# Routing tile by tile, a block table in three parts, and low weight parts that wait for the first gather's issue

### What does this kernel compute?

```python
def moe_ffn(h, router_w, router_b, w1, b1, w2, b2):
    ...
    logits = (hf @ router_w + router_b).astype(jnp.float32)
    top_vals, top_idx = lax.top_k(logits, TOP_K)
    gates = jax.nn.softmax(top_vals, axis=-1)
    ...
    sizes = jnp.bincount(e_flat, length=N_EXPERTS)
    padded = ((sizes + EXPERT_BLOCK - 1) // EXPERT_BLOCK) * EXPERT_BLOCK
    pad_end = jnp.cumsum(padded)
    pad_start = pad_end - padded
    ...
    dest = pad_start[e_sorted] + jnp.arange(A) - grp_start[e_sorted]
    ...
    block_expert = jnp.minimum(
        jnp.searchsorted(pad_end, jnp.arange(n_blk) * EXPERT_BLOCK, side='right'), N_EXPERTS - 1)
    ...
    ys = lax.map(expert_block, (xs, block_expert)).reshape(P, D)
    y_assign = ys[dest] * g_sorted[:, None].astype(ys.dtype)
    out = jax.ops.segment_sum(y_assign, tok_sorted, num_segments=N)
```

### Which lines change?

Routing becomes `route(t)`, called for tile 0 inside the loop over the projections, just ahead of the wait for tile 3's projection, and for tiles 1, 2 and 3 behind the loop; the logits of a tile go to bank `t % 2`, and each tile signals by itself. TensorE sums counts and ranks of tiles 0, 1 and 2 before it waits for tile 3's membership. The number of blocks comes from one comparison with four thresholds and one reduction. The block table is made in three parts: blocks 0 to 7 before `v_tables`, 8 to 27 behind the first one-hot, and 28 to 47 behind the first gather's issue. Positions and normalised gates are made behind `v_tables` instead of ahead of it. The first gather signals `g_first` when GpSimd has issued it; the first three low weight parts wait for that, and the third comes behind the low part of the gathered rows.

```diff
@@ -55,7 +55,9 @@
-C_N = C_EPS + 1
+C_THR = C_EPS + 1
+C_N = C_THR + S // P
+FIRST_BLKS = 8
@@ -80,6 +82,7 @@
+    c[:, C_THR:C_THR + S // P] = P * np.arange(S // P)
@@ -188,14 +191,16 @@
         hotT = view(36, S).rearrange("p (t q) -> p t q", t=NT)
         fin_y = [(w1_slots[:, 4:6, :], w1_slots[:, 6:8, :], w2_slots[:, 0:2, :], w2_slots[:, 2:4, :])[t] for t in range(NT)]
-        routing = view(50, 1024)
+        routing = view(34, 1024)
         lg = routing[:, 0:NT * NE].rearrange("p (t e) -> p t e", t=NT)
         memb = routing[:, 128:256].rearrange("p (t e) -> p t e", t=NT)
         pos = view(63, 128).rearrange("p (t e) -> p t e", t=NT)
-        eq4, tmp4 = (view(46 + 2 * i, NT * NE * TOPK).rearrange("p (t e k) -> p t e k", t=NT, e=NE) for i in range(2))
+        eq4 = sb("eq4", [P, NT, NE, TOPK])
+        tmp4 = view(46, NT * NE * TOPK).rearrange("p (t e k) -> p t e k", t=NT, e=NE)
+        nblk4 = view(46, NE * NT).rearrange("p (e b) -> p e b", e=NE)
         v8 = routing[:, 640:672].rearrange("p (t k) -> p t k", t=NT)
         i8 = routing[:, 672:704].bitcast(U32).rearrange("p (t k) -> p t k", t=NT)
         i8f = routing[:, 704:736].rearrange("p (t k) -> p t k", t=NT)
@@ -203,7 +208,7 @@
         gsum = routing[:, 752:756]
         cnt = routing[:, 768:800]
         nblk = routing[:, 800:832]
-        bend = routing[:, 832:864]
+        bend = view(51, NE)
         bstart = routing[:, 864:896]
         slot_no = arena[:, 63 * 256 + 128:64 * 256]
         vtab = view(55, NT * NE * 4).rearrange("p (t e c) -> p t e c", t=NT, c=4)
@@ -214,7 +219,7 @@
         gcol = sb("gcol", [P, MAXBLK])
         cur_out = sb("cur_out", [P, 1], U32)
         cur_tok = sb("cur_tok", [P, 1], U32)
-        cmp_be = view(0, MAXBLK * NE).rearrange("p (b e) -> p b e", b=MAXBLK)
+        cmp_be = view(48, 20 * NE).rearrange("p (b e) -> p b e", b=20)
         ps = ctx.enter_context(nc.psum_tensor("ps", [P, 8, 512], F32))
...
@@ -476,9 +481,13 @@
             pool.wait_ge(s["g_bf"], 4)
             nc.gpsimd.tensor_tensor(b_f32[64:96, :], b_f32[64:96, :], b_bf[64:96, :], ALU.subtract).then_inc(s["g_bf"], 1)
 
-            def gather(g):
+            def gather(g, first=False):
                 pool.wait_ge(b_idx, g + 1)
                 pool.sem_inc(b_issued, 1)
+                if first:
+                    pool.indirect_dma_start(xg, None, h2_d, bass.IndirectOffsetOnAxis(ap=cur_tok[:], axis=0), bounds_check=S - 1,
+                                            oob_is_err=False, engine_sem=s["g_first"]).then_inc(b_gat, 16)
+                    return
                 pool.indirect_dma_start(xg, None, h2_d, bass.IndirectOffsetOnAxis(ap=cur_tok[:], axis=0),
                                         bounds_check=S - 1, oob_is_err=False).then_inc(b_gat, 16)
 
@@ -506,7 +515,7 @@
             nc.gpsimd.memset(xg, 0.0).then_inc(g_xg, 1)
             pool.wait_ge(g_xg, 1)
-            gather(0)
+            gather(0, first=True)
             pool.wait_ge(b_gat, 16)
             step(0, sca=False)
             step(1, sca=False)
@@ -693,7 +702,7 @@
                 if 1 <= t < NT - 1:
                     h2T_evac(t - 1)
             h2T_evac(NT - 1)
-            act.wait_ge(s["v_gexp"], 1)
+            act.wait_ge(s["v_gexp"], NT)
             nc.scalar.activation(gk[:], gk[:], ACT.Exp).then_inc(s["a_gexp"], 1)
@@ -786,6 +795,7 @@
             high_x(0)
             step(0, last_y=False, tail=False, off=1, begin=NRING)
             step(1, last_y=False)
+            act.wait_ge(s["v_blocks"], 1)
             with act.Fori(2, last_b + 1) as g:
                 step(g)
             load_w2(last_b, expert(last_b))
@@ -1003,7 +1013,35 @@
             V.tensor_tensor(gate2, g2row, ps[:, 2:4, :].rearrange("p b n -> p (b n)"), ALU.add).then_inc(s["c_mod12"], 1)
             dve.wait_ge(l_x1, 16)
 
+            every = [P, NE, TOPK]
+            asg = cst[:, C_ASG:C_ASG + NT * TOPK].rearrange("p (t k) -> p t k", t=NT)
+            tab_r, tab_g = vtab[:, :, :, 0], vtab[:, :, :, 2]
+
+            def route(t):
+
+                dve.wait_ge(s["m_lg"], t + 1)
+                V.tensor_tensor(lg[:, t, :], ps[:, t % 2, NE * t:NE * t + NE], rb_sb[:], ALU.add).then_inc(s["v_lg"], 1)
+                dve.wait_ge(s["v_lg"], t + 1)
+                link(V.max(v8[:, t, :], lg[:, t, :]))
+                link(V.max_index(i8[:, t, :], v8[:, t, :], lg[:, t, :]))
+                link(V.tensor_copy(i8f[:, t, :], i8[:, t, :]))
+                link(V.tensor_tensor(eq4[:, t, :, :], cst[:, C_IOE:C_IOE + NE, None].to_broadcast(every),
+                                     i8f[:, t, None, 0:TOPK].to_broadcast(every), ALU.is_equal))
+                V.tensor_reduce(memb[:, t, :], eq4[:, t, :, :], AX.X, ALU.add).then_inc(s["v_memb"], 1)
+                V.tensor_tensor(gk[:, t, :], v8[:, t, 0:TOPK], v8[:, t, 0:1].to_broadcast([P, TOPK]),
+                                ALU.subtract).then_inc(s["v_gexp"], 1)
+                link(V.tensor_tensor(tmp4[:, t, :, :], eq4[:, t, :, :], asg[:, t, None, :].to_broadcast(every), ALU.mult))
+                link(V.tensor_reduce(tab_r[:, t, :], tmp4[:, t, :, :], AX.X, ALU.add))
+                dve.wait_ge(s["v_memb"], t + 1)
+                V.scalar_tensor_tensor(tab_r[:, t, :], memb[:, t, :], -float(EMPTY), tab_r[:, t, :], ALU.mult, ALU.add)
+                link(V.tensor_scalar(vtab[:, t, :, 1], memb[:, t, :], cst[:, C_TOK + t:C_TOK + t + 1], None, ALU.mult))
+
             for t in range(NT):
+                if t == NT - 1:
+                    V.memset(vtab[:, :, :, 3], 0.0)
+                    link(V.tensor_copy(slot_no, cst[:, C_SLOT:C_SLOT + P]))
+                    dve.wait_ge(s["c_mod12"], 3)
+                    route(0)
                 if t + 1 < NT:
                     mixT_evac(t + 1)
                 dve.wait_ge(s["m_out"], 2 * t + 2)
@@ -1021,58 +1059,43 @@
                 link(V.scalar_tensor_tensor(h2, x1[:, t, :], st[:, 132 + t:133 + t], gs2_row, ALU.mult, ALU.mult))
                 V.tensor_tensor(h2, h2, sh2_row, ALU.add).then_inc(s["v_h2"], 1)
 
-            dve.wait_ge(s["m_lg"], 1)
-            link(V.tensor_tensor(lg, ps[:, 0, 0:NT * NE].rearrange("p (t e) -> p t e", t=NT),
-                                 rb_sb[:, None, :].to_broadcast([P, NT, NE]), ALU.add))
-            for t in range(NT):
-                link(V.max(v8[:, t, :], lg[:, t, :]))
-                link(V.max_index(i8[:, t, :], v8[:, t, :], lg[:, t, :]))
-            link(V.tensor_copy(i8f, i8))
-            every = [P, NT, NE, TOPK]
-            link(V.tensor_tensor(eq4, cst[:, None, C_IOE:C_IOE + NE, None].to_broadcast(every),
-                                 i8f[:, :, None, 0:TOPK].to_broadcast(every), ALU.is_equal))
-            V.tensor_reduce(memb, eq4, AX.X, ALU.add).then_inc(s["v_memb"], 1)
-            V.tensor_tensor(gk, v8[:, :, 0:TOPK], v8[:, :, 0:1].to_broadcast([P, NT, TOPK]), ALU.subtract).then_inc(s["v_gexp"], 1)
-            asg = cst[:, C_ASG:C_ASG + NT * TOPK].rearrange("p (t k) -> p t k", t=NT)
-            tab_r, tab_g = vtab[:, :, :, 0], vtab[:, :, :, 2]
-            link(V.tensor_tensor(tmp4, eq4, asg[:, :, None, :].to_broadcast(every), ALU.mult))
-            link(V.tensor_reduce(tab_r, tmp4, AX.X, ALU.add))
-            dve.wait_ge(s["v_memb"], 1)
-            link(V.scalar_tensor_tensor(tab_r, memb, -float(EMPTY), tab_r, ALU.mult, ALU.add))
-            link(V.tensor_tensor(vtab[:, :, :, 1], memb, cst[:, C_TOK:C_TOK + NT, None].to_broadcast([P, NT, NE]), ALU.mult))
-            V.memset(vtab[:, :, :, 3], 0.0)
+            for t in range(1, NT):
+                route(t)
+
+            dve.wait_ge(s["m_cnt"], 1)
+            link(V.tensor_tensor(nblk4, ps[:, 2, 0:NE, None].to_broadcast([P, NE, NT]),
+                                 cst[:, None, C_THR:C_THR + NT].to_broadcast([P, NE, NT]), ALU.is_gt))
+            link(V.tensor_reduce(nblk, nblk4, AX.X, ALU.add))
+            link(V.tensor_tensor_scan(bend, cst[:, C_ONES:C_ONES + NE], nblk, 0.0, ALU.mult, ALU.add))
+            link(V.tensor_tensor(bstart, bend, nblk, ALU.subtract))
+            link(V.tensor_scalar(bstart, bstart, float(P), 1.0, ALU.mult, ALU.add))
+
+            def block_experts(lo, hi):
+                n = hi - lo
+                link(V.tensor_tensor(cmp_be[:, 0:n, :], bend[:, None, :].to_broadcast([P, n, NE]),
+                                     cst[:, C_IOB + lo:C_IOB + hi, None].to_broadcast([P, n, NE]), ALU.is_le))
+                link(V.tensor_reduce(egf[:, lo:hi], cmp_be[:, 0:n, :], AX.X, ALU.add))
+                link(V.tensor_scalar(egf[:, lo:hi], egf[:, lo:hi], float(NE - 1), None, ALU.min))
+                return V.tensor_copy(egi[:, lo:hi], egf[:, lo:hi])
+
+            block_experts(0, FIRST_BLKS)
+            V.tensor_copy(bendi[:, 0:NE], bend)
+            V.tensor_scalar(bendi[:, NE:NE + 1], bend[:, NE - 1:NE], 1.0, None, ALU.subtract)
```

(85 more changed lines are left out.)

### Where does the old version spend its time?

The page is one execution under the profiler, slowest core; times in us unless marked ns, Lnnn a source line. Parts: engine busy times, 40 slices in busy tenths (PEclk is TensorE's granted clock), DMA queues, the critical chain, the costliest instruction groups (busy, mean ns, idle before and its releaser), DMA issues.

```text
span 1696.3 us, 22572 instructions
## 1 busy us (share of the span) xinstructions
PE 1529.5 (90%) x6943; PEld 1215.0 (72%) x6944; DVE 1417.4 (84%) x1129; ACT 1060.1 (62%) x849; POOL 254.3 (15%) x151
## 2 busy tenths in 40 slices
PE   1990799837999999999999999999999999999992
PEld 1560357735888888888888888888888888888871
DVE  4199555664998999999999999999999989999987
ACT  1350374324677777777777777777777777777761
POOL 1293234210010000010000001000001000000103
PEclk9995897957999999999999999999999999999997
DMA  9873013174788887388888788888889885778864
GB/s 339 336 255 107 1 75 103 39 302 187 279 366 363 362 365 324 150 358 369 357 360 343 317 362 364 368 360 365 341 343 372 365 369 228 307 320 355 353 229 199
DMA packets 80050, 494.21 MB, mean 291 GB/s; under 512 B 13714, under 2 KB 14454, under 8 KB 26172
## 3 DMA queue, kind: packets, MB, share of 16 engines
q1 hardware_dynamic: 48908, 331.15, 47.7%
q10 hardware_dynamic: 19008, 138.42, 20.4%
q0 software_dynamic: 12112, 24.37, 4.2%
HBM read 489.15 MB, written 25.44 MB: 303 GB/s over the span
## 4 chain that ended last, share of the span: by engine, by line
PE 85%; DVE 11%; DMA 2%; issue 1%; SPq 1%; ACT 1%; DVEq 0%; ACTq 0%; POOLq 0%
PE ps L1538 30%; PE ps L1567 22%; PE ps L1541 15%; DVE arena L866 5%; PE ps L1294 3%; PE ps L1532 2%; PE ps L1521 2%; PE ps L1514 2%; PE ps L1413 2%; PE ps L1291 2%; PE ps L1504 2%; DMA w_slots<-in_w_mod 1%; PE ps L1557 1%; DMA arena<-h_scratch,cur_tok 1%; DVE arena L838 1%
## 5 line engine op out<-in xcount | busy, mean ns | idle before, releaser
L735 ACT ACTIVATE w_ring<-w_slots 128x2048 fp32r<-128x2048 f32 x272 | 521.6, 1919 | 262.9 <-PE ps L1541 172.6
L1102 DVE TENSOR_TENSOR w_ring<-w_slots,w_ring 128x2048 fp32r<-128x2048 f32 x272 | 616.6, 2287 | 77.7 <-ACT w_ring L735 73.6
L1538 PE MATMUL ps<-w_ring,xT 128*128 128x512 f32 x2176 | 556.7, 398 | 0.0
L1538 PEld LDWEIGHTS ps<-w_ring,xT 128*128 128x128 f32 x2176 | 406.4, 189 | 86.0 <-issue 0.6
L1567 PE MATMUL ps<-w_ring,aT 128*128 128x512 f32 x1632 | 384.6, 395 | 0.0
L1567 PEld LDWEIGHTS ps<-w_ring,aT 128*128 128x128 f32 x1632 | 308.0, 189 | 67.3 <-issue 0.3
L1108 DVE TENSOR_TENSOR w_ring<-w_slots,w_ring 128x2048 fp32r<-128x2048 f32 x136 | 308.2, 2286 | 25.7 <-ACT w_ring L739 25.7
L739 ACT ACTIVATE w_ring<-w_slots 128x2048 fp32r<-128x2048 f32 x136 | 261.1, 1922 | 63.9 <-PE ps L1541 53.8
L1541 PE MATMUL ps<-w_ring,xT 128*128 128x512 f32 x1088 | 293.0, 391 | 0.0
L1541 PEld LDWEIGHTS ps<-w_ring,xT 128*128 128x128 f32 x1088 | 205.4, 189 | 44.3
L488 POOL DMA_INDIRECT ys_scratch<-arena,cur_out x33 | 64.2, 1946 | 904.2 <-ACT arena L730 904.2
(11 more groups left out here) (255 smaller groups left out, 1297.8 us busy)
## 6 DMA issues: line engine op xcount, KB each, us to landing
w_slots<-in_exp_w SPq DMA_DIRECT2D x260, 1024.0 KB, 10.0
w_slots<-in_exp_w ACTq DMA_DIRECT2D x132, 1024.0 KB, 7.3
w_slots<-in_w_mod SPq DMA_DIRECT2D x16, 1024.0 KB, 18.8
w_slots<-in_w_in SPq DMA_DIRECT2D x8, 1024.0 KB, 21.0
w_slots<-in_w_mod SPq DMA_DIRECT2D x16, 512.0 KB, 4.8
w_slots<-ys_scratch SPq DMA_DIRECT2D x4, 2048.0 KB, 11.0
w_slots<-in_w_out SPq DMA_DIRECT2D x4, 1024.0 KB, 5.0
arena<-in_x SPq DMA_DIRECT2D x1, 2048.0 KB, 15.2
```

The lines of the kernel that those rows point to most:

```text
L735: nc.scalar.activation(w_ring[:, (k + off) % NRING, HI, :], w1_slots[:, k, :], ACT.Copy).then_inc(h_w1, 1)
L1102: V.tensor_tensor(w_ring[:, r, LO, :], w1_slots[:, k, :], w_ring[:, r, HI, :].bitcast(F32), ALU.subtract).then_inc(d_w1, 1)
L1538: T.matmul(ps[:, n, :], xT[:, x, k, :], w_ring[:, r, HI, 512 * n:512 * n + 512], start=False, stop=False)
```

### What were the times without the change?

| what | value |
|---|---|
| median of 3 runs | 1696.5 us (1695.39 to 1698.95) |
| profiled execution: its time, its span | 1698.12 us, 1696.3 us |
| busy share of the span | TensorE 90%, VectorE 84%, ScalarE 62%, GpSimd 15% |
| chain of work that ended last, by engine | TensorE 85%, VectorE 11%, DMA 2% |
| TensorE busy from 351 to 368, 380 to 387, 424 to 460 us | 6.53 of 17, 0.00 of 7, 36.00 of 36 us |
| granted TensorE clock there, share of full speed | 0.50, 0.50, 0.94 |
| HBM over the span | 303 GB/s |

### Faster or slower?

The kernel now needs 0.67% less time.

The changed kernel took 1685.84 us (median of 4 runs, 1685.00 to 1687.64), the kernel before 1697.72 us in the runs beside it (1695.39 to 1700.03). The ratio is 0.9933, 95% interval 0.9917 to 0.9948, or 11.9 us less. The forecast was 1683.4 us, with a range of 1680 to 1688.

What follows compares the result with a forecast made beforehand. The prediction took VectorE's serial routing chain, then TensorE nearly to the end, as the bound. Its terms, -10 + 2.7 - 5.8 = -13.1 us, gave 1683.4 us, range 1680 to 1688.

Steps and rivals of the forecast that it cites:

- What bounds the kernel there, and that an earlier start shifts everything behind it: Before the first gather everyone waits for one serial VectorE chain, 351.38 to 367.38; behind the gathered rows TensorE sets the chain.
- Tiles 0, 1 and 2 are routed in VectorE's idle time at no cost: Before the router's last product: routing these tiles, about 3 us each, fits VectorE's idle stretches of 8.83 and 6.80 us.
- Behind the last logits 6 us remain of 16, a gain of 10: Behind 351.38: tile 3 with counts about 3 us, the table for eight blocks about 3; 6 instead of 16, saving 10.
- Positions and gates behind the release cost 2.7 us: Between the block table and the first one-hot: positions and gates are now paid there, adding 2.7 us.
- The gather's issue was held by VectorE's subtractions, 5.8 us to gain: First gather: issue took 6.83 us beside three low-part subtractions, median 1.03; holding them back saves 5.8 us.
- The held low parts still end before the gathered rows are turned: At the first gather: the low-part subtractions, though held back, still finish before the gathered rows are turned.
- The landing stays, within 2 us: From the gather issue's end to its rows' landing: 7.3 us, may change by 2 either way through other queued weight loads.
- The strongest way to a slower kernel: Gather stays 6.8 us, third weight slot frees 7.7 us later, weight stream paces the blocks: 1704 us; chance of slower 0.02.

### Why was the prediction right, and which of its terms were not?

The main cause. The kernel went from 1697.72 to 1685.84 us, 11.9 us less, and all of it comes from one stretch, from the router's last logits to the first products of the first expert block: 40.31 us before and 27.01 after by the two traces, 13.30 us less. Behind it nothing changed, 1304.63 against 1304.69 us, since TensorE sets the pace there (in the changed kernel it is busy in 19.99 of the 20 us from 380 us on). With the low weight parts held until the first gather is issued, and nothing else changed, the stretch took 34.16 us, 6.15 less, and the kernel 1692.44. With the routing by tiles and the shorter first table, but without the hold, the stretch took 35.46 us, 4.85 less, and the kernel 1694.76. The remaining 2.30 us come only with both together, in the landing of the gathered rows.

- *What bounds the kernel there, and that an earlier start shifts everything behind it:* right. The two spans differ by 11.6 us, the first products of block 0 by 11.66.
- *Tiles 0, 1 and 2 are routed in VectorE's idle time at no cost:* right. From tile 0's logits to tile 3's the kernels take 20.94 and 20.97 us, and tile 0's routing takes 2.58 us where about 3 was forecast.
- *Behind the last logits 6 us remain of 16, a gain of 10:* this step failed in size. 8.62 of 16.02 us remain, a gain of 7.40. The block table took the 3 us foreseen (358.66 to 361.62), but tile 3 with the counts took 5.66 (353.00 to 358.66), not 3. VectorE was through with tile 3 at 355.69 and waited 2.97 us for TensorE, whose sums of the first three tiles the forecast had put at nothing. These are 12 small products, ranks and counts, and in TensorE's order they stand behind the router's last products and ahead of tile 3's count. Each of them costs 0.43 us at the granted clock of 0.50 there, the lower of the two levels. In the timeline of the changed kernel the first of the 12 and tile 3's count are these lines, 5.12 us apart:

```profile
352.82 0.61 PE L1518 MATMUL ps<-arena,cst 128*128 128x32 f32 x2
...
357.94 0.61 PE L1506 MATMUL ps<-arena,cst 128*128 128x32 f32 x2
```

  The trace of the kernel before had shown that price. A product of float32 stands in these traces as two records, so that the 20 records of the rank sums, 4.45 us, are 10 products:

```profile
355.50 1.92 PE L1476 MATMUL ps<-arena,cst 128*128 128x32 f32 x8 [4.15 <-DVE arena L1034]
...
357.23 4.45 PE L1481 MATMUL ps<-arena,cst 128*128 128x32 f32 x20
```

  These are the timeline's rows of the kernel before for its 4 counts and 10 ranks: 1.92 / 4 is 0.48 us and 4.45 / 10 is 0.45 us for one. In a run with the counts put ahead of the ranks the wait was gone, the tables were released 2.93 us sooner behind the last logits, and block 0 started 2.57 us sooner.
- *Positions and gates behind the release cost 2.7 us:* right, 2.71 (1.58 to 4.29 us from the release to the first one-hot). The second part of the block table added 0.29 us more ahead of the gather.
- *The gather's issue was held by VectorE's subtractions, 5.8 us to gain:* right in mechanism and size. The issue fell from 6.83 to 1.10 us in the changed kernel and also where the hold was the only change; without the hold it was 6.83 us again, even with every weight reload kept away until the rows had landed. In that run the DMA engines moved nothing from 374.00 to 376.80 us, and the issue was still held. So the DMA traffic is not the cause of the long issue.
- *The held low parts still end before the gathered rows are turned:* they did not, and it cost nothing. The rows are turned from 375.52 to 377.49 us; two low parts end at 377.90 and the third at 382.06. TensorE then waits for the low part of the rows, 2.52 us as against 2.53 before.
- *The landing stays, within 2 us:* this term missed; it fell by 3.16 us (7.32 to 4.16), outside that allowance. What else stands in the DMA queues decides it. For the reloads of the next weights an experiment shows it, by one execution: without the hold the landing took 6.88 us, and 2.25 with these reloads kept away. For the four 1 MB loads that the release of the tables sets off it is read from the traces alone. With the hold alone they were issued 5.75 us ahead of the issue's end, a reload followed 2.36 us behind it, and the landing took 6.91 us; no run parts these two. In the changed kernel the loads start earlier, 8.76 us ahead, since the release comes earlier, and the first reload starts at 375.72, behind the rows, since the low parts that release it are held. By the trace the loads are still in the way there for a while: the DMA engines were busy for 95% of the time from 371.30 to 374.50, and the rows reached TensorE at 375.52.
- *The strongest way to a slower kernel* (a gather slow for a reason of its own, and a weight stream that sets the pace): neither half of it held, by the 1.10 us issue and the equal time behind block 0.

That the sum came so close is luck: two errors cancel, 2.6 us too much for the routing and 3.2 us too little for the landing. In the stretch itself the forecast was -13.1 us and the traces show -13.30. The spans show 1.64 us less gain than that, since the profiled execution of the changed kernel reached the last logits at 353.00 us and that of the kernel before at 351.36. That difference is there already at 192 us, in code that the change does not touch; six kernels reach that point between 190.56 and 193.30 us, and the earliest is the one without the hold, whose code up to there is that of the changed kernel.

### What carries over to other kernels?

When one engine's serial chain holds up the others, cut it by what the next consumer needs first, but price the small work handed to the other engine with it: 12 tiny products at 0.43 us took 5.1 us, twice as long as the 2.6 us of VectorE's routing of a tile beside them, and their order (what the consumer waits for first) was worth 2.6 us. When a GpSimd-issued gather is long, look at what VectorE does in the same microseconds, and at which weight loads stand in the queues when the gather is issued: these are two waits, and each can be moved alone. And an earlier release moves loads too: here the loads were further along when the gather's issue ended, and the reloads had not begun; neither part of the change gave both.

### What did the runs show of the hardware?

In these traces a GpSimd gather by indices in SBUF does not get its turn between float32 subtractions on VectorE that have both inputs in SBUF and follow each other closely. Three times, in two executions without the hold, it started in the first of three such subtractions (those from 366.61, 428.77 and 369.14 us) and ended 0.98, 0.87 and 0.97 us behind the third; in the kernel before it was 0.98 us. Where no subtraction ran as it started, it took 1.00 to 1.10 us. That holds also where one started beside it a little later: at 406.43 us in the kernel before a gather began, 0.30 us ahead of a subtraction, and took 1.02 us; the subtraction took 2.29 us, as others do. The Trainium skill, page "SBUF — State Buffer", section "Who interferes with whom", says that a VectorE instruction with two SBUF inputs contends with a GpSimd instruction that reads SBUF, and that the order of issue decides which of the two blocks. The traces agree where the subtractions came first, 6.83 us against 1.10; where the gather came first they show no delay of the subtraction. The same section reports that a `tensor_tensor` did not stall a DMA issued from GpSimd in a probe; for this indirect gather the measurement differs, and it decides here.
